# Stick-breaking query and key copy-out: 64-row pieces from PSUM against 128-row moves and SBUF copies

## Chip, cores and metric

The kernel runs on one core of a Trainium2 chip. The metric is the device time of one execution in microseconds (us); the median of the runs is quoted. TensorE is called PE, VectorE DVE, ScalarE ACT, GpSimd POOL, SyncE SP. L689 is line 689 of the kernel before.

## The reference, cut to what matters

One encoder layer: RMSNorm of x (2048 x 1024), one combined projection, three groups of heads, a gate, an output projection, a norm and the residual. The change is in the group of 8 stick-breaking heads of 64 dimensions:

```python
def block(args):                       # 128 queries at a time, all keys
    qb, t0 = args
    z = jnp.einsum('bqhd,bkhd->bhqk', qb, k).astype(jnp.float32) * scale
    strict = key_idx[None, :] < q_idx[:, None]
    log_1mb = jnp.where(strict, jax.nn.log_sigmoid(-z), 0.0)
    between = lax.cumsum(log_1mb, axis=3, reverse=True) - log_1mb
    w = jnp.where(strict, jnp.exp(jax.nn.log_sigmoid(z) + between), 0.0)
    return jnp.einsum('bhqk,bkhd->bqhd', w.astype(v.dtype), v)
```

## The kernel before, in words

PE multiplies fp32r, a rounded fp32 at one pass. To keep fp32 accuracy every operand is split into a rounded high part and the rest (low part), and a product is high x high + high x low + low x high. The kernel goes through stages: norm and transposes, value and gate projections, a memory stage, the stick-breaking stage, a stage that mixes memory attention with the projections for differential attention, differential attention itself, and the output.

The stick-breaking stage is written out by hand. For each head there are 40 **steps** (`SB_STEPS`): four query tiles t of 512 columns, and for each the key blocks kb = 0 to 4t+3 of 128 rows, so 4 + 8 + 12 + 16. The last four blocks of a tile are diagonal: the step works on 512, 384, 256 and 128 columns and adds a mask matmul. So 16 of 40 steps are diagonal. Step i of a head runs on the engines as follows:
- PE, `sb_scores`: two matmuls of up to 512 columns into one PSUM bank, L689 and L690 (and the bf16 mask matmul L692 in a diagonal step).
- ACT: exp (L1088), log (L1093). DVE, `sb_softplus`: L1457, then a rounding to fp32r (CAST, L1460). POOL: the low part (L1699).
- PE, `sb_sums`: two matmuls (L701) that add the running sums onto the bank. ACT: exp (L1100).
- PE, `sb_values`: 2 to 8 matmuls of 65 columns in fp32 (L715). DVE, `sb_add`: one copy (L1471) or two operations (L1474, L1477) that fold the step into `acc`, on the semaphore `sb_acc`.

All engines walk through **slots**: in slot i PE does the scores of step i, the sums of step i-3 and the values of step i-4; ACT the log of i-1, the exp of i and the last exp of i-3; DVE the add of i-5 and the softplus of i-1. The values of step i wait until the add of step i-2 is done, because the two PSUM banks of the values alternate. Steps of the next head follow without a break (`Fori` over heads, `SB_LEAD` = 5 slots ahead).

Between the steps PE projects the queries and keys of the coming tile or head: 512 columns of sequence are one **quarter** n, its 24 matmuls (`project`, L668 to L670) are cut into eighths of three and laid into slots (`SB_PROJECT`, `SB_PART`), the first two eighths in one slot. The result stands in PSUM bank 7: rows 0 to 63 are q, rows 64 to 127 are k. Its **copy-out** before:
- ACT, `sb_stack_hi` (L1107, slot first+7): two moves of 64 rows, q high (scaled) to `sb_ma[0:64]`, k high to `sb_s[64:128]`.
- DVE, `sb_stack_lo` (slot first+8): L1484, q low to `sb_mb[64:128]`, and L1487, k low to `sb_s[0:64]`, both reading PSUM.
- SP, `double_q` (L417): one DMA copies q high to `sb_ma[64:128]`.

`sb_mb[0:64]` is zeroed once (L1504). So a score is `sb_s`ᵀ`sb_ma` + `sb_s`ᵀ`sb_mb`, both with 128 rows: (k low + k high) x q high, and k high x q low plus zeros. There are 4 copy-outs per head, 32 in all. Two of them (quarters 0 and 1 of the first head) stand in the lead, ahead of step 0.

Of the kernel before, what the change touches and what calls it, by code (L numbers as in the profile page):

```python
# [38 lines left out]
P = 128  # L39
# [92 lines left out]
def build(nc, x, mem, positions, w_wide, w_narrow, w_out, g_pre, g_post, g_mem, g_subln,  # L132
          df_lambda, const_sq, const_col, df_blocks_qk, out):
    ctx = ExitStack()
    with ctx:
# [43 lines left out]
        with ExitStack() as first:  # L179
# [104 lines left out]
        def col(k, u, n=1):  # L284
# [10 lines left out]
        pos_in, trig_ch, trig_val, trig_out = sem("pos_in"), sem("trig_ch"), sem("trig_val"), sem("trig_out")  # L295
        sp_ps, sp_act, sp_dve = sem("sp_ps"), sem("sp_act"), sem("sp_dve")
# [3 lines left out]
        sb_zero = sem("sb_zero")  # L300
        sb_v, sb_yout = [sem("sb_v0"), sem("sb_v1")], [sem("sb_yout0"), sem("sb_yout1")]
# [35 lines left out]
        def _(sp):  # L337
# [75 lines left out]

            def double_q(h, n):
                cols = slice(n * TQ, (n + 1) * TQ)
                sp.wait_ge(sp_act, h * 8 + (2 * n + 1))
                sp.dma_start(sb_ma[HD:P, cols].bitcast(F32), sb_ma[0:HD, cols].bitcast(F32)).then_inc(sp_dup[n % 2], 16)  # L417

            def stick(h, more):
                sp.wait_ge(w_lo_ok, h * DC + (C_SB + 1) * DC)  # L420
                sp.dma_start(w_raw_n, w_narrow[h + (C_SB + 1 - C_MK)]).then_inc(w_raw_in, 16)
                for t in range(NT):
                    if t == NT - 1 and more:
                        sp.wait_ge(sb_o, h * N_ST + (1 + SB_STEPS.index((NT - 1, 4, 0))))
                        load_v(h + 1, 0, 4)
                        double_q(h + 1, 1)
# [4 lines left out]
                    if t < 2:  # L431
                        double_q(h, t + 2)
                    elif t == 2 and more:
                        double_q(h + 1, 0)

            load_v(0, 0, 4)
            load_v(0, 4, SB)
            for n in range(2):
                double_q(0, n)
            with sp.Fori(0, SB_H - 1) as h:  # L440
# [157 lines left out]
        def _(pe):  # L598
# [140 lines left out]
            def sb_slot(h, i, more):  # L739
                for ahead, n, at in SB_AT[i]:  # L740
                    if at in SB_PART and (more or not ahead):
# [16 lines left out]
            pe.wait_ge(mm_ka, 4)  # L758
            pe.wait_ge(sb_zero, 1)
            for i in range(SB_LEAD):  # L760
# [24 lines left out]

            pe.wait_ge(sp_act, 8 * SB_H)
            pe.wait_ge(sp_dve, 8 * SB_H)
            for e in X_AT[-1]:
# [163 lines left out]
        def _(act):  # L952
# [148 lines left out]

            def sb_stack_hi(h, n, k, bank=7):

                cols = slice(n % NT * TQ, (n % NT + 1) * TQ)
                act.wait_ge(sp_ps, h * NT + (n + 1))
                dst, src, scale = ((sb_ma[0:HD, cols], ps[0:HD, bank, :], HD ** -0.5), (sb_s[HD:P, cols], ps[HD:P, bank, :], 1.0))[k]
                nc.scalar.activation(dst, src, ACT.Copy, scale=scale).then_inc(sp_act, 1)  # L1107

            def sb_slot(h, i, more):
# [6 lines left out]
                for ahead, n, at in SB_AT[i]:  # L1116
                    if at == SB_HI and (more or not ahead):
                        for k in range(2):
                            sb_stack_hi(h, ahead * NT + n, k)
                for dc in range(DC):  # L1120
# [4 lines left out]
            for q in range(2):  # L1125
                act.wait_ge(vg_out[q], 1 + 32 * 4 * (N_V + N_G))
            for n in range(2):
                for k in range(2):
                    sb_stack_hi(0, n, k, LEAD_BANK[n])
            for i in range(SB_LEAD):  # L1130
# [170 lines left out]
        def _(dve):  # L1301
# [176 lines left out]

            def sb_stack_lo(h, n, k, bank=7):

                cols = slice(n % NT * TQ, (n % NT + 1) * TQ)
                dve.wait_ge(sp_act, h * 8 + (2 * n + 2))
                if k == 0:
                    nc.vector.scalar_tensor_tensor(out=sb_mb[HD:P, cols], in0=ps[0:HD, bank, :], scalar=HD ** -0.5,  # L1484
                                                   in1=sb_ma[0:HD, cols].bitcast(F32), op0=ALU.mult, op1=ALU.subtract).then_inc(sp_dve, 1)
                if k == 1:
                    nc.vector.tensor_tensor(sb_s[0:HD, cols], ps[HD:P, bank, :], sb_s[HD:P, cols].bitcast(F32),  # L1487
                                            ALU.subtract).then_inc(sp_dve, 1)

            def sb_slot(h, i, more):  # L1490
                for ahead, n, at in SB_AT[i]:
                    if at == SB_LO and (more or not ahead):
                        for k in range(2):
                            sb_stack_lo(h, ahead * NT + n, k)
                if i >= 5:
# [7 lines left out]
            dve.wait_ge(trig_out, 32)  # L1503
            nc.vector.memset(sb_mb[0:HD, :].bitcast(F32), 0.0).then_inc(sb_zero, 1)  # L1504
            for n in range(2):
                for k in range(2):
                    sb_stack_lo(0, n, k, LEAD_BANK[n])
            for i in range(SB_LEAD):
# [178 lines left out]
        def _(pool):  # L1687
# [145 lines left out]
```

## Time and profile before

| | |
|---|---|
| median of 3 runs | 1882.38 us (1879.39 to 1884.07) |
| the profiled execution | 1886.26 us |
| its span, first to last instruction | 1884.5 us |
| granted PE clock, mean | 0.979 |
| PE busy | 1785.1 us (95%) |
| DVE, ACT, POOL busy | 1254.9, 1059.4, 608.1 us |
| stick-breaking stage | first score matmul at 383.73 us, last at 1099.2 us |

A profile is one execution; every duration here is of that one. Matmuls overlap in the pipeline, so the time that one costs in a row of them is the distance from its start to the next start, not its listed length. The granted clock has two levels, 1.00 of it is 2.4 GHz and 0.50 is 1.2 GHz. PEld is the loading of a matmul's weights, which normally runs beside the matmul before it.

### The profile page before, as it was taken

To read this page: it belongs to the slowest core of one execution; us is meant where nothing else is said; L and a number is where in the kernel's file an instruction comes from. 1 tells how busy PE (TensorE), PEld (TensorE's weight loads), DVE (VectorE), ACT (ScalarE), POOL (GpSimd) and SP (SyncE) were. 2 spreads that over 40 slices of the span, in tenths; PEclk is the share of its full clock that TensorE was granted. 3 is DMA by queue.
4 is the path that set the end of the run, shared out by engine and by line. 5 is a ranking of instruction groups with operands and counts; after the bars stand their busy time and mean duration, and the time that the engine had idled before them with its cause. 6 is when DMAs were issued, how large, how long until landed. Compare 5 with 4: busy or idle time off the path is not lost.

```text
span 1884.5 us, 34073 instructions
## 1 busy us (share of the span) xinstructions
PE 1785.1 (95%) x11424; PEld 1525.9 (81%) x11424; DVE 1254.9 (67%) x2639; ACT 1059.4 (56%) x2346; POOL 608.1 (32%) x563
## 2 busy tenths in 40 slices
PE   5999999899999999999999999999499999999998
PEld 5999999878888888888888887777377667778886
DVE  6713888768788887778787854344377777754553
ACT  6421112267776676767676643344399999972221
POOL 0000000035454554545555421101057666760000
PEclk9999999999999999999999899999599999999999
DMA  6423223210101010110101013324900414036532
GB/s 220 120 70 112 72 68 112 62 26 13 36 11 33 11 33 11 33 24 21 33 13 36 11 37 122 110 87 114 217 1 29 99 41 84 8 119 230 179 134 79
DMA packets 124464, 135.32 MB, mean 72 GB/s; under 512 B 82512, under 2 KB 95440, under 8 KB 122960
## 3 DMA queue, kind: packets, MB, share of 16 engines
q1 hardware_dynamic: 123744, 130.42, 24.3%
q0 software_dynamic: 624, 3.67, 0.8%
q8 instruction: 54, 0.88, 0.2%
q14 instruction: 42, 0.34, 0.1%
HBM read 87.92 MB, written 41.94 MB: 69 GB/s over the span
## 4 chain that ended last, share of the span: by engine, by line
PE 71%; ACT 10%; DVE 8%; issue 6%; POOL 2%; DMA 2%; SPq 0%; ACTq 0%; DVEq 0%; POOLq 0%
PE ps L715 9%; PE ps L668 6%; PE ps L669 6%; PE ps L670 6%; PE ps L701 5%; PE ps L651 4%; PE ps L653 4%; PE ps L652 4%; PE ps L917 3%; PE ps L919 3%; PE ps L918 3%; ACT p L1201 3%; PE ps L886 3%; PE ps L690 3%; PE ps L689 3%
## 5 line engine op out<-in xcount | busy, mean ns | idle before, releaser
L1699 POOL TENSOR_TENSOR ring_r<-ring,sp_hi 128x512 fp32r<-128x512 f32 (+1 forms) x320 | 360.6, 1127 | 383.6 <-DVE sp_hi L1460 383.6
L715 PEld LDWEIGHTS ps<-v,ring 128*128 128x128 f32 x2176 | 287.0, 193 | 46.6 <-DVE acc L1477 16.1
L715 PE MATMUL ps<-v,ring 128*128 128x65 f32 x2176 | 284.7, 270 | 15.6 <-DVE acc L1477 8.9
L1088 ACT ACTIVATE ring<-ps 128x512 f32<-128x512 f32 (+1 forms) x320 | 171.1, 535 | 193.3 <-PE ps L690 108.5
L651 PE MATMUL ps<-w_hl,ht_hi 128*128 128x256 f32 x768 | 213.6, 278 | 0.7 <-DVE w_hl L1304 0.6
L652 PE MATMUL ps<-w_hl,ht_hi 128*128 128x256 f32 x768 | 213.3, 278 | 0.0
L653 PE MATMUL ps<-w_hl,ht_lo 128*128 128x256 f32 x768 | 213.3, 278 | 0.0
L1579 DVE TENSOR_REDUCE small<-ps 128x1 f32<-128x1024 f32 (+4 forms) x192 | 169.0, 907 | 60.4 <-PE ps L847 49.1
L1457 DVE SCALAR_TENSOR_TENSOR ring<-ring,ps 128x512 f32<-128x512 f32 (+1 forms) x320 | 192.1, 600 | 21.6 <-ACT ring L1093 18.4
L668 PE MATMUL ps<-ht_hi,w_hl 128*128 128x512 f32 x448 | 201.2, 449 | 3.2 <-DVE sb_s L1487 2.3
L1729 POOL TENSOR_TENSOR p<-p 128x1024 f32<-128x1024 f32 (+4 forms) x96 | 165.3, 1735 | 116.7 <-ACT p L1210 116.7
L1201 ACT ACTIVATE p<-ps,small 128x1024 f32<-128x1024 f32 (+4 forms) x192 | 164.5, 864 | 35.7 <-DVE small L1583 35.3
L1093 ACT ACTIVATE ring<-ring 128x512 f32<-128x512 f32 (+1 forms) x320 | 181.3, 566 | 0.8
L1100 ACT ACTIVATE ring<-ps 128x512 f32<-128x512 f32 (+1 forms) x320 | 170.5, 533 | 17.1 <-PE ps L701 15.1
L669 PE MATMUL ps<-ht_lo,w_hl 128*128 128x512 f32 x448 | 177.0, 395 | 0.0
L670 PE MATMUL ps<-ht_hi,w_hl 128*128 128x512 f32 x448 | 176.4, 394 | 0.0
L886 PE MATMUL ps<-at,v 128*64 128x128 f32 x1088 | 152.9, 280 | 0.0
L1474 DVE SCALAR_TENSOR_TENSOR acc<-ps,acc 128x256 f32<-128x256 f32 (+3 forms) x288 | 108.7, 378 | 65.6 <-PE ps L715 62.2
L651 PEld LDWEIGHTS ps<-w_hl,ht_hi 128*128 128x128 f32 x768 | 144.6, 188 | 1.2 <-DVE ring L1437 1.0
L652 PEld LDWEIGHTS ps<-w_hl,ht_hi 128*128 128x128 f32 x768 | 144.7, 188 | 0.0
L653 PEld LDWEIGHTS ps<-w_hl,ht_lo 128*128 128x128 f32 x768 | 144.2, 188 | 0.0
L886 PEld LDWEIGHTS ps<-at,v 128*64 128x64 f32 x1088 | 114.5, 136 | 28.6 <-issue 26.8
(200 smaller groups left out, 3771.3 us busy)
## 6 DMA issues: line engine op xcount, KB each, us to landing
xb<-in_x SPq DMA_DIRECT2D x16, 512.0 KB, 4.0
gate_scr<-ring SPq DMA_DIRECT2D x64, 128.0 KB, 1.8
cs<-rot_scr SPq DMA_DIRECT2D x32, 256.0 KB, 3.9
gb<-gate_scr SPq DMA_DIRECT2D x16, 512.0 KB, 3.7
yb<-y_scr SPq DMA_DIRECT2D x16, 512.0 KB, 4.6
xr<-in_x SPq DMA_DIRECT2D x16, 512.0 KB, 4.3
out_y<-ob SPq DMA_DIRECT2D x16, 512.0 KB, 2.9
w_raw<-in_w_narrow SPq DMA_DIRECT2D x15, 512.0 KB, 4.3
```

The costliest lines, as they stand in the source:

```text
L651: pe.matmul(dst, ht_hi[:, dc, s:s + P], w_hi(WIDE, dc), start=(dc == 0), stop=False)
L652: pe.matmul(dst, ht_hi[:, dc, s:s + P], w_lo(WIDE, dc), start=False, stop=False)
L653: mm = pe.matmul(dst, ht_lo[:, dc, s:s + P], w_hi(WIDE, dc), start=False, stop=(dc == DC - 1))
L668: pe.matmul(ps[:, bank, :], w_hi(NARROW, dc), ht_hi[:, dc, cols], start=(dc == 0), stop=False)
L669: pe.matmul(ps[:, bank, :], w_hi(NARROW, dc), ht_lo[:, dc, cols], start=False, stop=False)
L670: mm = pe.matmul(ps[:, bank, :], w_lo(NARROW, dc), ht_hi[:, dc, cols], start=False, stop=(dc == DC - 1))
L715: mm = pe.matmul(ps[:, 4 + i % 2, j * (HD + 1):(j + 1) * (HD + 1)], ring[:, 4 + i % 2, j * P:(j + 1) * P], v1[:, kb, :], start=True, stop= ...
L886: mm = pe.matmul(ps[0:HD, 7, o0:o0 + P], v, at[:, G % 3, n * P:(n + 1) * P], start=(kb == 0), stop=(kb == row))
L1093: nc.scalar.activation(ring[:, i % 4, j0 * P:], ring[:, i % 4, j0 * P:], ACT.Ln, bias=1.0).then_inc(sb_ln, 1)
L1201: nc.scalar.activation(dst, df_ps(j)[:, 0:keys], ACT.Exp, bias=bias, scale=-1.0, accum_out=total).then_inc(df_e, 1)
L1457: nc.vector.scalar_tensor_tensor(out=sp_, in0=sp_, scalar=Z_MAX, in1=ps[:, Z_BANK[i % 5], j0 * P:], op0=ALU.min, op1=ALU.max).then_inc(sb_ ...
L1699: nc.gpsimd.tensor_tensor(ring_r[:, i % 4, j0 * P:], ring[:, i % 4, j0 * P:], sp_hi[:, i % 4, j0 * P:].bitcast(F32), ALU.subtract).then_in ...
```

## The change

The projection's columns are swapped, so bank 7 holds k in rows 0 to 63 and q in rows 64 to 127. The copy-out becomes:
- ACT, `sb_raw` (slot first+7): one move of 128 rows to the new SBUF tile `kq` (one buffer), with a scale per row (1 for k, 1/8 for q). Bank 7 is free after it.
- DVE, `sb_top` (next slot): one rounding of 128 rows, `kq` to `sb_ma`: k high in rows 0 to 63, q high in rows 64 to 127.
- POOL, `sb_rest`: one difference of 128 rows, `kq - sb_ma` to `sb_mb`: k low, q low. It stands ahead of POOL's own difference of that step.
- SP, `spread`: k high to `sb_s[64:128]`; after POOL, k low to `sb_s[0:64]`; after both have landed, q high over k high in `sb_ma[0:64]`.

The second score matmul takes rows 64 to 127 alone, since `sb_mb[0:64]` now holds k low. The eighths go one to a slot, and each quarter begins one slot earlier, so that its last eighth stays where it was and the copy-out comes one slot earlier. The weight splits move one slot (two for the last pair). PE waits on `sp_dup` at 48 per quarter, which stands for all three DMAs.

```diff
-SB_PROJECT = ((0, 2, 1), (0, 3, 11), (1, 0, 21), (1, 1, 31), (1, 2, 41))
+SB_PROJECT = ((0, 2, 0), (0, 3, 10), (1, 0, 20), (1, 1, 30), (1, 2, 40))
-SB_PART = {0: (0, 1), 1: (2,), 2: (3,), 3: (4,), 4: (5,), 5: (6,), 6: (7,)}
-SB_HI, SB_LO = 7, 8
-SB_SPLIT = (12, 13, 14, 15, 16, 17, 21, 22)
+SB_RAW, SB_HI = DC - 1, DC
+SB_SPLIT = (11, 12, 13, 14, 15, 16, 19, 20)
...
-            def double_q(h, n):
-                cols = slice(n * TQ, (n + 1) * TQ)
-                sp.wait_ge(sp_act, h * 8 + (2 * n + 1))
-                sp.dma_start(sb_ma[HD:P, cols].bitcast(F32), sb_ma[0:HD, cols].bitcast(F32)).then_inc(sp_dup[n % 2], 16)
+            def spread(h, n):
+                cols = slice(n % NT * TQ, (n % NT + 1) * TQ)
+                landed, before = sp_dup[n % 2], n // 2 * 48
+                sp.wait_ge(sp_top, h * NT + (n + 1))
+                sp.dma_start(sb_s[HD:P, cols].bitcast(F32), sb_ma[0:HD, cols].bitcast(F32)).then_inc(landed, 16)
+                sp.wait_ge(sp_rest, h * NT + (n + 1))
+                sp.dma_start(sb_s[0:HD, cols].bitcast(F32), sb_mb[0:HD, cols].bitcast(F32)).then_inc(landed, 16)
+                sp.wait_ge(landed, h * 96 + (before + 32))
+                sp.dma_start(sb_ma[0:HD, cols].bitcast(F32), sb_ma[HD:P, cols].bitcast(F32)).then_inc(landed, 16)
...
-                    n = i // N_ST * NT + t + 1
-                    pe.wait_ge(sp_act, h * 8 + 2 * n)
-                    pe.wait_ge(sp_dve, h * 8 + 2 * n)
-                    pe.wait_ge(sp_dup[t % 2], h * 32 + 16 * (i // N_ST * 2 + t // 2 + 1))
+                    pe.wait_ge(sp_dup[t % 2], h * 96 + 48 * (i // N_ST * 2 + t // 2 + 1))
...
                 pe.matmul(z, sb_s[:, kb * P:(kb + 1) * P], sb_ma[:, cols], start=True, stop=False)
-                mm = pe.matmul(z, sb_s[:, kb * P:(kb + 1) * P], sb_mb[:, cols], start=False, stop=True)
+                mm = pe.matmul(z, sb_s[HD:P, kb * P:(kb + 1) * P], sb_mb[HD:P, cols], start=False, stop=True)
...
-                        if at == 0:
-                            k = ahead * NT + n
-                            pe.wait_ge(sp_act, h * 8 + 2 * k)
-                            pe.wait_ge(sp_dve, h * 8 + 2 * k)
-                        project(h + (C_SB + ahead), n, 7, sp_ps, SB_PART[at])
+                        if at == 0:
+                            pe.wait_ge(sp_raw, h * NT + (ahead * NT + n))
+                        project(h + (C_SB + ahead), n, 7, sp_ps, (at,))
...
-            def sb_stack_hi(h, n, k, bank=7):
-
-                cols = slice(n % NT * TQ, (n % NT + 1) * TQ)
+            def sb_raw(h, n, bank=7):
+                if n:
+                    act.wait_ge(sp_rest, h * NT + n)
                 act.wait_ge(sp_ps, h * NT + (n + 1))
-                dst, src, scale = ((sb_ma[0:HD, cols], ps[0:HD, bank, :], HD ** -0.5), (sb_s[HD:P, cols], ps[HD:P, bank, :], 1.0))[k]
-                nc.scalar.activation(dst, src, ACT.Copy, scale=scale).then_inc(sp_act, 1)
+                nc.scalar.activation(kq[:], ps[:, bank, :], ACT.Copy, scale=kq_scale).then_inc(sp_raw, 1)
...
-            def sb_stack_lo(h, n, k, bank=7):
+            def sb_top(h, n):
...
+                dve.wait_ge(sp_raw, h * NT + (n + 1))
+                nc.vector.tensor_copy(sb_ma[:, cols], kq[:]).then_inc(sp_top, 1)
...
+            def sb_rest(h, n):
+
+                cols = slice(n % NT * TQ, (n % NT + 1) * TQ)
+                pool.wait_ge(sp_top, h * NT + (n + 1))
+                pool.sem_inc(pool_go, 1)
+                nc.gpsimd.tensor_tensor(sb_mb[:, cols], kq[:], sb_ma[:, cols].bitcast(F32), ALU.subtract).then_inc(sp_rest, 1)
...
-    narrow += [head("sb_q", "sb_k", h) for h in range(SB_H)]
+    narrow += [head("sb_k", "sb_q", h) for h in range(SB_H)]
```

## Rows read from the trace of the kernel before

**Rows 1.** The page: busy time by engine, and the chain that ended last.
```profile
PE 1785.1 (95%) x11424; PEld 1525.9 (81%) x11424; DVE 1254.9 (67%) x2639; ACT 1059.4 (56%) x2346; POOL 608.1 (32%) x563
...
PE 71%; ACT 10%; DVE 8%; issue 6%; POOL 2%; DMA 2%; SPq 0%; ACTq 0%; DVEq 0%; POOLq 0%
```

**Rows 2.** Busy time by window: span, PE, PEld, DVE, ACT, POOL, clock, DMA, GB/s.
```profile
568.00:662.00 94.00, 91.96 (x572) 79.22 (x571) 75.55 (x181) 65.39 (x142) 46.85 (x42) 1.00 0.10 22
...
1063.00:1073.00 10.00, 10.00 (x40) 9.17 (x41) 6.63 (x19) 3.92 (x11) 4.29 (x4) 0.51 0.01 2
```

**Rows 3.** Timeline of PE, two steps without projection: start, us, what.
```profile
538.58 0.40 PE L701 MATMUL ps<-sp_hi,negtri 128*128 128x512 f32 x1
538.81 0.40 PE L701 MATMUL ps<-ring_r,negtri 128*128 128x512 f32 x1
...
540.64 0.40 PE L701 MATMUL ps<-ring_r,negtri 128*128 128x512 f32 x1
541.52 1.11 PE L715 MATMUL ps<-v,ring 128*128 128x65 f32 x8 [0.48 <-DVE acc L1471]
```

**Rows 4.** Timeline of DVE at the same copy-out.
```profile
539.60 0.68 DVE L1484 SCALAR_TENSOR_TENSOR sb_mb<-ps,sb_ma 64x512 fp32r<-64x512 f32 x1 [0.91 <-ACT sb_s L1107]
...
541.04 0.42 DVE L1471 COPY acc<-ps 128x256 f32<-128x256 f32 x1
```

**Rows 5.** Waits of PE and PEld, 360 to 1106: total us, times, longest.
```profile
PEld ps L692 <- issue: 14.0, 64, 0.3
PE ps L715 <- DVE acc L1477: 8.9, 16, 0.7
PE ps L715 <- DVE acc L1471: 6.7, 15, 0.5
```

**Rows 6.** Groups by line and shape: busy us, mean ns, idle before.
```profile
L1699 POOL TENSOR_TENSOR ring_r<-ring,sp_hi 128x512 fp32r<-128x512 f32 x224 | 289.9, 1294 | 299.3 <-DVE sp_hi L1460 299.3
...
L1460 DVE CAST sp_hi<-ring 128x512 fp32r<-128x512 f32 x224 | 96.6, 431 | 7.7
```

**Rows 7.** What touches `sb_ma`: ns min/median/max, first and last start in us.
```profile
L689 PE MATMUL ps<-sb_ma,sb_s x320: 221/397/774, 383.7 to 1099.2; 128*128 128x512 f32 x128, 128*128 128x256 f32 x32
L1107 ACT ACTIVATE sb_ma<-ps x32: 579/586/594, 378.5 to 1056.7; 64x512 fp32r<-64x512 f32 x32
...
DMA to landing us min/median/max: 2.2/2.2/2.5
```

**Rows 8.** Timeline of PE where memory attention begins 64-row matmuls.
```profile
1181.70 0.39 PE L670 MATMUL ps<-ht_hi,w_hl 128*128 128x512 f32 x1
1182.02 0.39 PE L800 MATMUL ps<-w_hl,qm_hi 64*128 64x256 f32 x2
1182.24 0.29 PE L801 MATMUL ps<-w_hl,qm_hi 64*128 64x256 f32 x2
1182.36 0.29 PE L802 MATMUL ps<-w_hl,qm_lo 64*128 64x256 f32 x2
```

**Rows 9.** Timeline of PE in differential attention, shapes 128*64 and 128*128.
```profile
1489.54 0.60 PE L886 MATMUL ps<-at,v 128*64 128x128 f32 x4
1490.07 0.73 PE L847 MATMUL ps<-df_k,df_q 128*128 128x512 f32 x2
1490.64 0.60 PE L870 MATMUL ps<-ident,p 128*128 128x128 f32 x4
```

**Rows 10.** Timeline of POOL and DVE in the last head.
```profile
1081.70 1.29 POOL L1699 TENSOR_TENSOR ring_r<-ring,sp_hi 128x512 fp32r<-128x512 f32 x1 [0.46 <-DVE sp_hi L1460]
...
1082.48 0.80 DVE L1460 CAST sp_hi<-ring 128x512 fp32r<-128x512 f32 x1
```

**Rows 11.** Timeline of the lead and of the first head up to step 12.
```profile
386.72 0.47 PE L668 MATMUL ps<-ht_hi,w_hl 128*128 128x512 f32 x1 [2.30 <-DVE sb_s L1487]
...
402.94 0.59 ACT L1107 ACTIVATE sb_ma<-ps 64x512 fp32r<-64x512 f32 x1
...
410.90 0.40 PE L689 MATMUL ps<-sb_ma,sb_s 128*128 128x512 f32 x1
```

More of the change, by code:

```diff
@@ L199, in build @@
                 sp_hi = sb("sp_hi", [P, 4, TQ], F32R, a)
+                kq = sb("kq", [P, TQ], F32, a)
             with ExitStack() as a:
@@ L232, in build @@
         gsub_b = small[:, 64:128]
+        kq_scale = small[:, 62:63]
         lam_in = small[:, 128:256]
@@ L295, in build @@
         pos_in, trig_ch, trig_val, trig_out = sem("pos_in"), sem("trig_ch"), sem("trig_val"), sem("trig_out")
-        sp_ps, sp_act, sp_dve = sem("sp_ps"), sem("sp_act"), sem("sp_dve")
+        sp_ps, sp_raw, sp_top, sp_rest = sem("sp_ps"), sem("sp_raw"), sem("sp_top"), sem("sp_rest")
         sp_dup = [sem("sp_dup0"), sem("sp_dup1")]
@@ L299, in build @@
             sem("sb_" + n) for n in ("z", "e", "ln", "sp", "hi", "lo", "cum", "w", "o", "acc", "ch"))
-        sb_zero = sem("sb_zero")
         sb_v, sb_yout = [sem("sb_v0"), sem("sb_v1")], [sem("sb_yout0"), sem("sb_yout1")]
@@ L425, in stick @@
                         load_v(h + 1, 0, 4)
-                        double_q(h + 1, 1)
+                        spread(h, NT + 1)
                         sp.wait_ge(sb_o, h * N_ST + (1 + N_ST))
@@ L430, in stick @@
                     sp.dma_start(y_rows[t][:, :, bass.ts(h, HD)], acc[:, t % 2]).then_inc(sb_yout[t % 2], 16)
[L431 to L434, printed above, removed]
+                    if t < 2 or t == 2 and more:
+                        spread(h, t + 2)
             load_v(0, 0, 4)
@@ L438, in _ @@
             for n in range(2):
-                double_q(0, n)
+                spread(0, n)
             with sp.Fori(0, SB_H - 1) as h:
@@ L740, in sb_slot @@
                 for ahead, n, at in SB_AT[i]:
-                    if at in SB_PART and (more or not ahead):
+                    if at < DC and (more or not ahead):
                         if at == 0:
-                            k = ahead * NT + n
-                            pe.wait_ge(sp_act, h * 8 + 2 * k)
-                            pe.wait_ge(sp_dve, h * 8 + 2 * k)
-                        project(h + (C_SB + ahead), n, 7, sp_ps, SB_PART[at])
+                            pe.wait_ge(sp_raw, h * NT + (ahead * NT + n))
+                        project(h + (C_SB + ahead), n, 7, sp_ps, (at,))
                 if more or i < N_ST:
@@ L758, in _ @@
             pe.wait_ge(mm_ka, 4)
-            pe.wait_ge(sb_zero, 1)
             for i in range(SB_LEAD):
@@ L784, in x_exchange @@
                 pe.matmul(ps[:, X_PAIRED, :], rotperm[:], ring[:, X_SRC, :], start=True, stop=True).then_inc(df_px, 1)
-            pe.wait_ge(sp_act, 8 * SB_H)
-            pe.wait_ge(sp_dve, 8 * SB_H)
+            pe.wait_ge(sp_raw, NT * SB_H)
             for e in X_AT[-1]:
@@ L1116, in sb_slot @@
                 for ahead, n, at in SB_AT[i]:
-                    if at == SB_HI and (more or not ahead):
-                        for k in range(2):
-                            sb_stack_hi(h, ahead * NT + n, k)
+                    if at == SB_RAW and (more or not ahead):
+                        sb_raw(h, ahead * NT + n)
                 for dc in range(DC):
@@ L1126, in _ @@
                 act.wait_ge(vg_out[q], 1 + 32 * 4 * (N_V + N_G))
+            act.wait_ge(const_ok, 7)
             for n in range(2):
-                for k in range(2):
-                    sb_stack_hi(0, n, k, LEAD_BANK[n])
+                sb_raw(0, n, LEAD_BANK[n])
             for i in range(SB_LEAD):
@@ L1322, in _ @@
             nc.vector.memset(v1[:, :, HD:HD + 1], 1.0).then_inc(lam_ch, 1)
+            nc.vector.memset(kq_scale[0:HD], 1.0).then_inc(const_ok, 1)
+            nc.vector.memset(kq_scale[HD:P], HD ** -0.5).then_inc(const_ok, 1)
             nc.vector.memset(eps_col, EPS).then_inc(df_scale, 1)
@@ L1477, in sb_add @@
                 nc.vector.tensor_tensor(a, o[:, :, 0:HD], a, ALU.subtract).then_inc(sb_acc, 1)
-            def sb_stack_lo(h, n, k, bank=7):
+            def sb_top(h, n):
                 cols = slice(n % NT * TQ, (n % NT + 1) * TQ)
[L1482 to L1488, printed above, removed]
+                dve.wait_ge(sp_raw, h * NT + (n + 1))
+                nc.vector.tensor_copy(sb_ma[:, cols], kq[:]).then_inc(sp_top, 1)
             def sb_slot(h, i, more):
                 for ahead, n, at in SB_AT[i]:
-                    if at == SB_LO and (more or not ahead):
-                        for k in range(2):
-                            sb_stack_lo(h, ahead * NT + n, k)
+                    if at == SB_HI and (more or not ahead):
+                        sb_top(h, ahead * NT + n)
                 if i >= 5:
@@ L1503, in _ @@
             dve.wait_ge(trig_out, 32)
-            nc.vector.memset(sb_mb[0:HD, :].bitcast(F32), 0.0).then_inc(sb_zero, 1)
             for n in range(2):
-                for k in range(2):
-                    sb_stack_lo(0, n, k, LEAD_BANK[n])
+                sb_top(0, n)
             for i in range(SB_LEAD):
@@ L1692, in _, with stick @@
                 nc.gpsimd.dma_start(mk_raw[k], w_narrow[k]).then_inc(mk_in, 16)
-            with pool.Fori(0, SB_H) as h:
+            def sb_rest(h, n):
[3 more added lines that the diff above has]
+                nc.gpsimd.tensor_tensor(sb_mb[:, cols], kq[:], sb_ma[:, cols].bitcast(F32), ALU.subtract).then_inc(sp_rest, 1)
+            def stick(h, more):
                 for i in range(N_ST):
+                    for ahead, n, at in SB_AT[i + 1]:
+                        if at == SB_HI and (more or not ahead):
+                            sb_rest(h, ahead * NT + n)
                     j0 = SB_STEPS[i % N_ST][2]
@@ L1700, in _ @@
                                             sp_hi[:, i % 4, j0 * P:].bitcast(F32), ALU.subtract).then_inc(sb_lo, 1)
+            for n in range(2):
+                sb_rest(0, n)
+            with pool.Fori(0, SB_H - 1) as h:
+                stick(h, True)
+            stick(SB_H - 1, False)
             for f in range(len(X_D)):
@@ L1788, with head @@
     kv = np.asarray(w_mem_kv)[0]
-    def head(q, k, h):
-        return np.concatenate([part[q][:, h * HD:(h + 1) * HD], part[k][:, h * HD:(h + 1) * HD]], axis=1)
+    def head(first, second, h):
+        return np.concatenate([part[n][:, h * HD:(h + 1) * HD] for n in (first, second)], axis=1)
     narrow = [kv[:, c * P:(c + 1) * P] for c in range(4)]
-    narrow += [head("sb_q", "sb_k", h) for h in range(SB_H)]
+    narrow += [head("sb_k", "sb_q", h) for h in range(SB_H)]
     narrow += [part["m_q"][:, k * P:(k + 1) * P] if kind == "m" else head("df_q", "df_k", k)
```

## The prediction

> **What bounds the kernel now.** I read the page first: PE is busy 95% of the span and the chain that ended last runs 71% through PE [rows 1]. That is an average over stages, so the windows of the stick-breaking stage come next: in a plain stretch of 94 us PE is busy 91.96, DVE 75.55, ACT 65.39 and POOL 46.85 us, at the full granted clock [rows 2]. PE sets the pace there. A microsecond of ACT, DVE or POOL work counts only if PE waits for it, and a microsecond added to PE's own row of matmuls counts in full.
>
> The timeline shows what PE's row consists of. A matmul of 512 columns holds it for 0.23 us: that far apart start the two sums (538.58 and 538.81) [rows 3]. One step later the values start not 0.23 but 0.88 us behind the second sum (540.64 to 541.52), because they wait for DVE's add [rows 3]. That is the stall of a copy-out. DVE's side of it: it sat idle 0.91 us until ACT's second 64-row move was done, then ran L1484 and L1487, and only at 541.04 began the add (L1471) for which PE waited [rows 4]. From 538.69 (539.60 less 0.91) to 541.04 DVE was held for 2.35 us. The list of waits has 31 such waits of PE on the two add lines [rows 5], for 32 copy-outs.
>
> **What the change takes off PE's path.** At 0.88 less 0.23, 0.65 us each, the 31 waits are worth 20 us. The new hold on DVE: the wait for ACT falls by the second move, 0.59 [rows 7], from 0.91 to 0.32; the rounding of 128x512 takes 0.43 [rows 6]. It reads and writes SBUF like the CAST L1460, and one such CAST that began inside a POOL difference took 0.80 us and ended 0.29 after POOL (1083.28 against 1082.99) [rows 10]. Here the rounding can begin inside POOL's difference of the step before, whose length is 1.29 [rows 6]. The worst hold is then about 0.32 + 0.9 + 0.43 = 1.65 us, at least 0.7 less than 2.35 and so more than the stall of 0.65. I take all 20 us; the ends are 20 and 0.
>
> **What costs nothing, and what hides it.** ACT does one move of 512 columns instead of two (0.59 us less, 32 times); DVE loses about 0.9 us of work per copy-out and the zeroing of `sb_mb`. Neither sets the pace [rows 2], so this counts only through the stall. POOL gains 32 differences of 1.29 us [rows 6], 41 us in a stage where it is about half busy; a difference that comes late is needed by PE three slots later. If that cover went, the sums would wait up to 1.3 us at a copy-out. The eighths are the same 24 matmuls per quarter, and one per slot instead of two in the first slot moves 0.7 us of PE from one slot to the next. The two added memsets of one column are in the setup. SP issues two more DMAs per quarter, and its third waits for the other two; behind it in SP's queue stand the store of the next tile (at least 8 steps away), and for quarter 1 the second part of the next head's values, which waits for the head's last value matmul anyway.
>
> The new chain is longer for PE, though: move 0.59, rounding 0.43 to 1.3, difference 1.29, two DMA round trips of 2.2 each [rows 6, 7], 6.7 to 7.6 us against 1.2 us of moves, 1.4 us of DVE work and a DMA of 2.2 beside it. The tightest place is quarter 2, needed at step 12. In the first head that step begins at 410.90 [rows 11]; ACT's move began at 402.94 [rows 11], and even if it began no earlier now (it is one slot earlier), the last DMA lands at 409.6 to 410.5. That is in time by a little, and the longer slots below give it more. Cost 0, at worst 8 heads x 1 us.
>
> **The lead.** Before, the first score starts at 383.7 [rows 7] and the next eighth is held until 386.72, of which 2.30 us is a wait for DVE [rows 11]. New: ACT's first move can begin at 378.5 as before [rows 7], and move, rounding, difference and two round trips end near 385.4, so the first score is 1.7 us later, while the second move, right behind the second projection (383.7), frees bank 7 near 384.3, and an eighth fills part of the gap. I take -1 us, between -3 and +2.
>
> **What the change adds to PE.** The second score matmul now uses 64 rows, and every matmul around it uses 128. The trace of before has no such pair here, but two later stages change PE's shape. Where memory attention starts, the last 128-row projection matmul L670 is followed by the 64-row L800 after 0.32 us instead of 0.23: +0.09. Then L800 to L801 takes 0.22 us where L801 to L802, the same pair of 256 columns, takes 0.12: +0.10 [rows 8]. So the step into 64 rows costs 0.19 us, a pause and then the weight load that is normally hidden. The other direction I read from differential attention, where 128*64 is followed by 128*128: two L847 of 512 columns take 0.57 us to the next matmul (1490.07 to 1490.64) where 2 x 0.23 is 0.46: +0.11, rounded to 0.10 as on the way in [rows 9]; with the same pause of 0.09 the way back costs 0.19 too. (A wait on a semaphore is not the reason: the sums wait on one in every step and still come 0.23 apart.)
>
> The Trainium skill, page TensorEngine Tiling (Array Packing), section Key Properties, says that a change of tiling mode drains TensorE. By a pause of that kind alone, without the weight load, the sum below would have 58 us instead of 109.
>
> A plain step now has the way in and the way back to L701: 0.38 us. In a diagonal step the way back lands on the bf16 mask matmul L692, whose weight load is not hidden now either (0.22 us of idle in each of 64 [rows 5]), so I add only the pause: 0.28 us. The 8 heads have 24 x 8 = 192 plain and 16 x 8 = 128 diagonal steps: 192 x 0.38 + 128 x 0.28 = 73 + 36 = 109 us. The ends: pauses alone, 320 x 0.18 = 58 us; both parts everywhere, 320 x 0.38 = 122 us; and 0 if no change of shape takes place. I take 109, since the nearest rows have both parts. With 0.38 us more per step DVE, ACT and POOL also get more room, which speaks once more for the stall going.
>
> **Sum.** 109 - 20 - 1 = +88 us. The profiled execution took 1886.26 us, 1.8 around a span of 1884.5, and lies 3.9 above the median; +88 makes it 1974, and the median 1882.4 becomes 1970.
>
> **The rivals.**
> - **Only the pause.** The weight load of the 64-row matmul is pulled ahead after all, as weights for other rows of the array might be. 58 - 20 - 1 = +37: 1919 us. Against it: L800's first distance to L801 shows the load in the open [rows 8].
> - **The stall stays.** POOL's added difference and the rounding block one another, the adds come as late as before, and the 20 us are not won: 109 - 1 = +108, 1990 us. For it: the CAST of 0.80 us [rows 10]. Against it: the smaller hold and the longer slots.
> - **Faster: the 64-row matmul costs what the 128-row one did.** The place is the distances L689 to L690 to the sums; if they stay at 0.23 us, the kernel gains 20 + 1 us: 1861. It decides as soon as a change of shape costs under 21 us / 640 = 0.03 us. Against it stand [rows 8, 9], each over 0.09. The Trainium skill, page TensorE: Matmul & The Clock Gate, section Why this matters for your kernels, says that a single matmul of small K takes the same time as one of K = 128; by that the time is the 1861 of this rival.
> - **The last head's clock.** With no projection left, the clock fell to 0.51 for 10 us there [rows 2]. If the added pauses make it stay low to the stage's end, some 32 us run at half speed and the 22 steps in it have 8 us more to double: +40 on the forecast, 2010 us.
>
> **How the numbers follow.** A measurement of this kernel can tell about 0.3%, 5.6 us, from no change. Chances: the forecast 0.62 (its own range is 1950 to 1985, from the weight loads in diagonal steps, the lead and the DMA chain), only the pause 0.13, the stall stays 0.12, faster 0.08, the clock 0.05. The range of 8 in 10 takes in the first three: from 1914 (pauses alone, the lead at -3, and the last head's clock dip of 10 us cured, which is worth up to 5) to 2005 (122 us, no stall won). Faster by over 0.3%: 0.08. Within 0.3%: 0.02, for prices of a change of shape near 0.03 us. Slower: 0.90.
>
> **What would show it.** In the changed profile: L690's successor as a 64*128 matmul, with distances of about 0.32 us from L689 to it, 0.42 to the first sum and 0.33 to the second; idle time of PEld before these weight loads put down to "issue", as before L886 and L800 now; a plain slot without projection near 2.2 us instead of 1.83; the waits of L715 on the adds gone. POOL's new group of 32 at 1.29 us and the rounding at 0.43 to 1.3 us. The forecast is wrong if the distances stay at 0.23, if L715 still waits 31 times for DVE, or if PE stands before step 12 for the third DMA.

## The result, and the profile after

The changed kernel takes **1960.63 us** (median; 1958.4 to 1961.8) against 1882.98 (1879.08 to 1890.55) for the kernel before beside it: ratio **1.0415** [1.0399, 1.0431], 78 us slower. The profiled execution took 1961.26 us with a span of 1959.5, 75.0 more than the span before. Line numbers are now those of the changed kernel, whose sums stay at L701 and values at L715.

The page of the changed kernel, busy time by engine and the chain that ended last:

```profile
PE 1878.8 (96%) x11424; PEld 1513.0 (77%) x11424; DVE 1230.2 (63%) x2608; ACT 1053.8 (54%) x2314; POOL 648.3 (33%) x595
...
PE 81%; ACT 6%; DVE 5%; issue 3%; DMA 2%; POOL 2%; SPq 1%; ACTq 0%; DVEq 0%; POOLq 0%
```

DVE and ACT do less and POOL 40 us more than before [rows 1]. PE has the same 11424 matmuls, is busy 94 us longer, and holds 81% of the chain instead of 71%. Windows of the changed kernel (span, PE, PEld, DVE, ACT, POOL, clock, DMA share, GB/s): a plain stretch of the stage, and the last head.

```profile
586.00:680.00 94.00, 94.00 (x504) 69.48 (x504) 64.21 (x155) 58.81 (x123) 45.77 (x40) 1.00 0.14 31
...
1130.00:1145.00 15.00, 15.00 (x90) 11.58 (x89) 12.45 (x32) 11.50 (x24) 9.49 (x8) 1.00 0.13 27
1145.00:1160.00 15.00, 15.00 (x84) 11.15 (x83) 13.03 (x30) 12.14 (x24) 8.21 (x7) 1.00 0.05 10
1160.00:1175.00 15.00, 15.00 (x88) 11.34 (x87) 12.81 (x28) 11.32 (x21) 9.04 (x7) 1.00 0.01 2
```

In 94 us PE issues 504 matmuls where it issued 572 [rows 2], and yet it is listed as busy all the time: the pauses lie under the modelled ends of the matmuls. The busy share looks perfect and hides the loss; the starts show it. A timeline of PE, a step without projection and the start of a diagonal one:

```profile
529.66 0.47 PE L689 MATMUL ps<-sb_ma,sb_s 128*128 128x512 f32 x1
530.06 0.50 PE L690 MATMUL ps<-sb_mb,sb_s 64*128 64x512 f32 x1
530.49 0.50 PE L701 MATMUL ps<-sp_hi,negtri 128*128 128x512 f32 x1
530.83 0.39 PE L701 MATMUL ps<-ring_r,negtri 128*128 128x512 f32 x1
531.06 1.00 PE L715 MATMUL ps<-v,ring 128*128 128x65 f32 x8
...
532.65 0.40 PE L689 MATMUL ps<-sb_ma,sb_s 128*128 128x512 f32 x1
532.97 0.50 PE L690 MATMUL ps<-sb_mb,sb_s 64*128 64x512 f32 x1
533.40 0.23 PE L692 MATMUL ps<-sb_mask,ident_b 128*128 128x128 bf16 x1
533.44 0.47 PE L701 MATMUL ps<-sp_hi,negtri 128*128 128x512 f32 x1
...
538.60 0.38 PE L690 MATMUL ps<-sb_mb,sb_s 64*128 64x256 f32 x1
538.92 0.23 PE L692 MATMUL ps<-sb_mask,ident_b 128*128 128x128 bf16 x1
```

The step into 64 rows takes 0.32 us (532.65 to 532.97) instead of 0.23, the 64-row matmul holds PE 0.43 us (530.06 to 530.49), and the first sum behind it 0.34. (The 0.40 of the first line contains what follows the values before it.) The columns themselves cost what they did: from a 64-row matmul of 512, 384, 256 and 128 columns to its mask PE takes 0.43, 0.37, 0.31 and 0.25 us in the middle heads, 0.06 for each 128 columns; with 128 rows it was 0.24, 0.18 and 0.12 for the first three, the same slope. What came on top is 0.19 in each of these three. The waits of PE and PEld, 360 to 1180 us (total, times, longest):

```profile
PEld ps L690 <- issue: 93.7, 302, 0.4
...
PEld ps L701 <- issue: 37.0, 152, 0.2
...
PEld ps L692 <- issue: 13.7, 64, 0.2
...
PEld ps L689 <- DMA sb_ma<-sb_ma: 0.5, 1, 0.5
```

Two new lines put PEld's idle time before the weights of L690 and L701 down to "issue": loads no longer pulled ahead. In the kernel before, L690's load began 0.23 us ahead of its matmul (538.11 and 538.34); in the changed kernel both are listed from 406.96 on in the diagonal step shown here:

```profile
406.96 0.18 PEld L690 LDWEIGHTS ps<-sb_mb,sb_s 64*128 64x128 f32 x1 [0.25 <-issue]
406.96 0.38 PE L690 MATMUL ps<-sb_mb,sb_s 64*128 64x256 f32 x1
```

The 31 waits of PE's L715 on the adds [rows 5] are gone. The new copy-out, as what touches `kq` (ns min/median/max, first and last start):

```profile
L1102 ACT ACTIVATE kq<-ps,small x32: 681/682/687, 379.0 to 1131.4; 128x512 f32<-128x512 f32 x32
L1479 DVE CAST sb_ma<-kq x32: 426/428/448, 379.9 to 1132.2; 128x512 fp32r<-128x512 f32 x32
L1687 POOL TENSOR_TENSOR sb_mb<-kq,sb_ma x32: 1271/1282/1291, 380.6 to 1132.8; 128x512 fp32r<-128x512 f32 x32
```

Rounding and difference never blocked one another. The last of the three DMAs of the tightest quarter was issued at 407.32; with the 2.2 us of landing [rows 7] it is there at 409.5, and step 12 begins 2.5 us later:

```profile
407.32 0.46 SPq L422 DMA_DIRECT2D sb_ma<-sb_ma  x1
...
412.01 0.40 PE L689 MATMUL ps<-sb_ma,sb_s 128*128 128x512 f32 x1
```

**Where the 75 us are**, by the first score matmul of each head in both timelines: the first score comes 2.6 us later (383.73 to 386.32), head 0 is 7.6 longer, heads 1 to 6 take 100.67 us each instead of 90.2, 6 x 10.47 = 62.8, the last head is 2.9 longer, and what follows is 1 shorter: 2.6 + 7.6 + 62.8 + 2.9 - 1 = 74.9.

One of the middle heads: 24 plain steps at 0.39, 12 diagonal ones at 0.29 and 4 of 128 columns at 0.24 add 9.4 + 3.4 + 1.0 = 13.8 us; the copy-out stalls that are gone take off 3.2, by the distances of the steps where they lay; 10.6 are left, against 10.47 measured.

### The profile page after: what moved, and what is told of

The parts are those of the page before. It is cut to its first block, busy times and chain, and to the rows that moved or that the text cites. A ratio compares the mean times of both kernels' runs of the same rounds, so it can differ in the third digit from the quotient of the medians.

```text
span 1959.5 us, 34072 instructions
## 1 busy us (share of the span) xinstructions
PE 1878.8 (96%) x11424; PEld 1513.0 (77%) x11424; DVE 1230.2 (63%) x2608; ACT 1053.8 (54%) x2314; POOL 648.3 (33%) x595
## 4 chain that ended last, share of the span: by engine, by line
PE 81%; ACT 6%; DVE 5%; issue 3%; DMA 2%; POOL 2%; SPq 1%; ACTq 0%; DVEq 0%; POOLq 0%
PE ps L715 12%; PE ps L701 9%; PE ps L690 6%; PE ps L671 6%; PE ps L672 5%; PE ps L673 5%; PE ps L654 4%; PE ps L656 4%; PE ps L655 4%; PE ps L689 3%; PE ps L913 3%; PE ps L915 3%; PE ps L914 3%; PE ps L882 3%; ACT p L1195 3%
## 5 line engine op out<-in xcount | busy, mean ns | idle before, releaser
L715 PEld LDWEIGHTS ps<-v,ring 128*128 128x128 f32 x2176 | 286.9, 191 | 19.6 <-DVE acc L1473 0.3
L715 PE MATMUL ps<-v,ring 128*128 128x65 f32 x2176 | 279.0, 268 | 0.1
L690 PE MATMUL ps<-sb_mb,sb_s 64*128 64x512 f32 (+1 forms) x320 | 147.8, 462 | 0.0
L701 PE MATMUL ps<-sp_hi,negtri 128*128 128x512 f32 (+1 forms) x320 | 146.2, 457 | 0.0
```

The costliest lines, as they stand in the source:

```text
L690: mm = pe.matmul(z, sb_s[HD:P, kb * P:(kb + 1) * P], sb_mb[HD:P, cols], start=False, stop=True)
L701: mm = pe.matmul(ps[:, Z_BANK[i % 5], j0 * P:TQ], negtri[:], part[:, i % 4, j0 * P:TQ], start=False, stop=True, skip_group_check=True)
L715: mm = pe.matmul(ps[:, 4 + i % 2, j * (HD + 1):(j + 1) * (HD + 1)], ring[:, 4 + i % 2, j * P:(j + 1) * P], v1[:, kb, :], start=True, stop= ...
```

## The experiments

The theory: changing TensorE's shape twice per step costs some 110 us, and the new copy-out by itself is a gain. Rivals: the longer copy-out chain or the order of single eighths is what costs; the price belongs to the 64-row matmul itself and not to the change of shape; POOL's added difference holds DVE up. All ratios are against the kernel before on the same chip (its median is 1882.18 us beside experiments 1 to 4 and 1883.74 beside 5 to 7).

**1. The 64-row matmul alone, in the kernel before.** Rows 0 to 63 of `sb_mb` are zeros there, so nothing else changes.

```diff
-mm = pe.matmul(z, sb_s[:, kb * P:(kb + 1) * P], sb_mb[:, cols], start=False, stop=True)
+mm = pe.matmul(z, sb_s[HD:P, kb * P:(kb + 1) * P], sb_mb[HD:P, cols], start=False, stop=True)
```

> The kernel before with one edit: the second score matmul takes rows 64 to 127 alone (the zero rows are left out, so the result is the same). Theory, the change of PE's shape is the whole cost: per plain step about 0.39 us more and per diagonal step 0.28, 110 us in all, less the stall at the copy-outs as far as the slower steps hide it (0 to 26 us): 1967 to 1993 us. Distances: first to second score matmul 0.33 instead of 0.23, second to first sum 0.42, first to second sum 0.34. Rival, the cost comes with the new copy-out (POOL's added difference, the rounding that waits for POOL, three DMAs): nothing of that is in here, so 1883 us and distances of 0.23.

Measured: 1967.74 us, ratio 1.0446 [1.0412, 1.0479]. One edit of one line makes all of the loss and more. Its waits, 360 to 1180 us:

```profile
PEld ps L690 <- issue: 89.3, 294, 0.4
...
PEld ps L701 <- issue: 37.2, 153, 0.2
...
PEld ps L715 <- DVE acc L1477: 5.3, 15, 0.5
...
PE ps L715 <- DVE acc L1477: 1.4, 7, 0.2
```

The two "issue" lines are those of the changed kernel. And the stall of the old copy-out is nearly gone without any new copy-out (15.6 us over 31 waits before [rows 5], 1.4 over 7 now): the longer slots hide it. What the new copy-out still brings at this pace is not shown: 1.0446 less 1.0415 would be 6 us, but the two intervals overlap.

**2. The change without its 64-row matmul.** Both score matmuls have 128 rows again. For that `sb_mb[0:64]` is zeroed once, POOL writes the low parts over `kq`, and a fourth DMA brings q low to `sb_mb[64:128]`.

```diff
...
-sp.dma_start(sb_s[0:HD, cols].bitcast(F32), sb_mb[0:HD, cols].bitcast(F32)).then_inc(landed, 16)
-sp.wait_ge(landed, h * 96 + (before + 32))
+sp.dma_start(sb_s[0:HD, cols].bitcast(F32), kq[0:HD, :]).then_inc(landed, 16)
+sp.dma_start(sb_mb[HD:P, cols].bitcast(F32), kq[HD:P, :]).then_inc(landed, 16)
+sp.wait_ge(landed, h * 128 + (before + 48))
...
-mm = pe.matmul(z, sb_s[HD:P, kb * P:(kb + 1) * P], sb_mb[HD:P, cols], start=False, stop=True)
+mm = pe.matmul(z, sb_s[:, kb * P:(kb + 1) * P], sb_mb[:, cols], start=False, stop=True)
...
-act.wait_ge(sp_rest, h * NT + n)
+act.wait_ge(sp_dup[(n - 1) % 2], h * 128 + ((n - 1) // 2 * 64 + 48))
...
-nc.gpsimd.tensor_tensor(sb_mb[:, cols], kq[:], sb_ma[:, cols].bitcast(F32), ALU.subtract).then_inc(sp_rest, 1)
+nc.gpsimd.tensor_tensor(kq[:].bitcast(F32R), kq[:], sb_ma[:, cols].bitcast(F32), ALU.subtract).then_inc(sp_rest, 1)
...
```

> The changed kernel without the change of shape: the second score matmul on all 128 rows, with rows 0 to 63 of its moving operand zeroed once as before. For that POOL's difference is written in place over the copy tile, and a fourth DMA takes the low part of q to its rows. Theory: the cost of 110 us goes and the copy-out's gain stays, 20 to 26 us from the 31 waits on DVE's add: 1855 to 1863 us, faster than both kernels, with the values matmul no longer waiting for the add, although the steps run at the old pace of 1.83 us. Rival, the new copy-out holds DVE or POOL as long as the old one at that pace: 1880 to 1886 us and about 31 waits again. Rival, the copy-out chain itself is what made the changed kernel slow: near 1960 us.

Measured: **1863.08 us**, ratio 0.9893 [0.9868, 0.9919]: faster than both kernels, and 98 us less than the change as it was made. A middle head takes 88.0 us. Its plain step (the sums here are of a diagonal one), and its waits:

```profile
408.74 0.40 PE L690 MATMUL ps<-sb_ma,sb_s 128*128 128x512 f32 x1
408.97 0.39 PE L691 MATMUL ps<-sb_mb,sb_s 128*128 128x512 f32 x1
409.20 0.34 PE L702 MATMUL ps<-sp_hi,negtri 128*128 128x384 f32 x1
```

```profile
PEld ps L702 <- POOL ring_r L1700: 9.4, 20, 0.9
...
PE ps L702 <- POOL ring_r L1700: 3.5, 12, 0.8
```

All distances are 0.23 us again. Of the waits of the values on the adds one of 0.2 us is left; a smaller one has come instead: POOL's own difference now stands behind the copy-out's, and the sums wait for it in 12 places.

**3. The order alone, in the kernel before.** The old copy-out with single eighths.

```diff
-SB_PROJECT = ((0, 2, 1), (0, 3, 11), (1, 0, 21), (1, 1, 31), (1, 2, 41))
+SB_PROJECT = ((0, 2, 0), (0, 3, 10), (1, 0, 20), (1, 1, 30), (1, 2, 40))
-SB_PART = {0: (0, 1), 1: (2,), 2: (3,), 3: (4,), 4: (5,), 5: (6,), 6: (7,)}
+SB_PART = {at: (at,) for at in range(DC)}
-SB_SPLIT = (12, 13, 14, 15, 16, 17, 21, 22)
+SB_SPLIT = (11, 12, 13, 14, 15, 16, 19, 20)
```

> The kernel before with the changed order of work alone: one eighth per slot, each quarter one slot earlier, and with it the old copy-out one slot earlier. Theory: the stall comes from DVE's hold of 2.35 us, which is the same, so most of the 31 waits stay: 1875 to 1886 us. Rival, the two eighths in one slot and the place of the copy-out make the stall: the gain of 20 to 26 us comes from here, 1857 to 1863 us.

Measured: 1900.13 us, ratio 1.0097 [1.0069, 1.0126], slower; I had expected no difference. Waits 360 to 1180 us, and the windows of its last head:

```profile
PEld ps L715 <- DVE acc L1477: 35.8, 31, 1.3
...
PE ps L715 <- DVE acc L1477: 16.8, 24, 0.9
...
PE ps L701 <- POOL ring_r L1699: 7.0, 23, 0.8
```

```profile
1068.00:1078.50 10.50, 9.10 (x56) 7.49 (x55) 8.13 (x19) 8.87 (x18) 4.77 (x4) 1.00 0.12 26
1078.50:1102.40 23.90, 23.90 (x92) 21.47 (x91) 15.08 (x38) 11.88 (x26) 9.88 (x9) 0.50 0.03 6
```

Every wait on an add now names the two-operation add (L1477); before, 15 of 31 named the single copy L1471 [rows 5]. A copy-out one slot earlier meets other work of DVE, and sums wait too. By the distances of the affected steps the stalls are some 37 us where they were 20 by the same count, and the stretch at half clock grew from 10 to 24 us, worth some 7. That sums to 24; this profile's span is 21.6 above that of before.

**4. Twice as many 64-row matmuls, the same changes of shape.** Each 512-column one is cut into two of 256.

```diff
-pe.matmul(z, sb_s[:, kb * P:(kb + 1) * P], sb_ma[:, cols], start=True, stop=False)
-mm = pe.matmul(z, sb_s[HD:P, kb * P:(kb + 1) * P], sb_mb[HD:P, cols], start=False, stop=True)
+pe.matmul(z, sb_s[:, kb * P:(kb + 1) * P], sb_ma[:, cols], start=True, stop=True, skip_group_check=True)
+for half in range(2 if j0 == 0 else 1):
+    w = 256 if j0 == 0 else TQ - j0 * P
+    c0 = t * TQ + j0 * P + half * 256
+    mm = pe.matmul(ps[:, Z_BANK[i % 5], j0 * P + half * 256:j0 * P + half * 256 + w],
+                   sb_s[HD:P, kb * P:(kb + 1) * P], sb_mb[HD:P, c0:c0 + w], start=False, stop=True, skip_group_check=True)
```

> The changed kernel with the 64-row matmul of every 512-column step cut into two of 256 columns, one behind the other: the same columns and the same number of changes of shape, but 224 more 64-row matmuls and weight loads. Theory, the price is per change of shape: the second half follows the first after 0.11 to 0.12 us and the time stays at 1957 to 1968 us. Rival, each 64-row matmul or its weight load is slow by itself by about 0.2 to 0.29 us: 45 to 65 us more, 2005 to 2026 us.

Measured: 1960.04 us, ratio 1.041 [1.0369, 1.0452]; the changed kernel has 1.0415. PE's timeline:

```profile
532.25 0.40 PE L689 MATMUL ps<-sb_ma,sb_s 128*128 128x512 f32 x1
532.57 0.38 PE L693 MATMUL ps<-sb_mb,sb_s 64*128 64x256 f32 x1
532.79 0.28 PE L693 MATMUL ps<-sb_mb,sb_s 64*128 64x256 f32 x1
533.00 0.23 PE L697 MATMUL ps<-sb_mask,ident_b 128*128 128x128 bf16 x1
```

0.32 us in and 0.43 for both halves together, as with one matmul, although PE and PEld have 224 instructions more. The price is per change of shape. One thing I had expected did not come: the second half follows the first after 0.22 us, not 0.11 to 0.12, and the mask follows the second half after another 0.21. The 256 columns of a half take 0.12 where no shape changes [rows 8], so the 0.19 that the 64-row matmul has on top falls in two parts, about 0.1 behind the first 64-row matmul and about 0.1 ahead of the next 128-row one. The step into 64 rows then costs about 0.1 before it and 0.1 behind, and the way back to a sum the same.

**5 to 7. What of the change the gain of experiment 2 needs.** Each starts from experiment 2. Fifth: the old order (`SB_PROJECT`, `SB_PART`, `SB_SPLIT` of the kernel before). Sixth: POOL's copy-out difference behind the step's own. Seventh: that difference on DVE, behind the rounding.

```diff
-SB_PROJECT = ((0, 2, 0), (0, 3, 10), (1, 0, 20), (1, 1, 30), (1, 2, 40))
+SB_PROJECT = ((0, 2, 1), (0, 3, 11), (1, 0, 21), (1, 1, 31), (1, 2, 41))
+SB_PART = {0: (0, 1), 1: (2,), 2: (3,), 3: (4,), 4: (5,), 5: (6,), 6: (7,)}
...
```

> The new copy-out on 128 rows (as in e2) in the old order of work: two eighths in a quarter's first slot, every quarter one slot later, the weight splits in their old slots. Theory, after e3 (where the new order alone cost 18 us): the gain of e2 comes from the copy-out's shorter hold of DVE, and the old place is at least as good for it: 1852 to 1866 us, no waits of the values matmul on DVE's add. Rival, the new order is what the short copy-out needs, one eighth in the slot of the tightest wait: 1870 us or more, with waits of the values or sums back.

Measured: 1872.23 us, ratio 0.995 [0.9936, 0.9965], above the range of the theory and in that of the rival, but the waits are others than the rival named: the scores wait, for a DMA. Waits (360 to 1110 us) and the rounding among what touches `kq`:

```profile
PEld ps L691 <- DMA sb_ma<-sb_ma: 11.6, 8, 1.6
PE ps L691 <- DMA sb_ma<-sb_ma: 10.6, 9, 2.6
```

```profile
L1482 DVE CAST sb_ma<-kq x32: 427/1346/1451, 379.2 to 1047.4; 128x512 fp32r<-128x512 f32 x32
```

The chain of copies is late by one slot, and PE stands at step 12 for the third DMA, 9.4 us in all by distances. The rounding, 0.43 us in the changed kernel, has a median of 1.35 here: the one in the first head began at 402.65, inside a POOL difference (402.42 to 403.70), and ended at 403.99. The Trainium skill, page SBUF — State Buffer, section Who interferes with whom, says that where a DVE and a GpSimd operation contend for the port pair that they share, the second one blocks fully until the first is done. These times agree with such a hold in kind: the rounding ended only after the difference, by 0.29 us, which is less than the 0.43 that it takes alone.

```diff
-for ahead, n, at in SB_AT[i + 1]:
-    if at == SB_HI and (more or not ahead):
-        sb_rest(h, ahead * NT + n)
...
+for ahead, n, at in SB_AT[i + 1]:
+    if at == SB_HI and (more or not ahead):
+        sb_rest(h, ahead * NT + n)
```

The lines taken out stand ahead of the step's own difference, those put in behind it.

> e2 with POOL's difference of the copy-out behind the step's own difference instead of ahead of it. In e2 PE waits 12 times for POOL before the sums (3.5 us; 4.7 us by the distances at steps 10 and 30). Theory, those waits come from the copy-out's 1.28 us on POOL: they go, 1855 to 1861 us. Rival, the next step's difference is then late instead and PE waits there as long: 1860 to 1866 us, the waits one step on. Rival, the DMAs start 1.8 us later and the scores of quarter 2 wait for the third: 8 waits of up to 1 us, 1863 to 1872 us.

Measured: 1883.52 us, ratio 0.9999 [0.9987, 1.0011]: the whole gain is lost, and the time is above every range that I had named. The last rival had the wait for the third DMA right and its price too low. Waits (360 to 1110 us), PE's timeline at step 12 of the second head, and windows behind that step and behind the same step two and four heads later:

```profile
PEld ps L690 <- DMA sb_ma<-sb_ma: 16.5, 9, 2.0
...
PE ps L690 <- DMA sb_ma<-sb_ma: 12.5, 9, 1.5
```

```profile
500.75 0.40 PE L674 MATMUL ps<-ht_hi,w_hl 128*128 128x512 f32 x1
502.68 0.60 PE L690 MATMUL ps<-sb_ma,sb_s 128*128 128x512 f32 x1 [1.53 <-DMA sb_ma<-sb_ma]
```

```profile
503.00:506.00 3.00, 3.00 (x13) 2.83 (x12) 0.01 (x1) 1.80 (x4) 0.00 (x0) 0.50 0.00 0
...
683.80:687.20 3.40, 3.40 (x13) 3.21 (x14) 0.00 (x0) 1.80 (x4) 0.00 (x0) 0.51 0.00 0
868.20:871.00 2.80, 2.80 (x10) 2.32 (x10) 2.07 (x5) 0.95 (x4) 0.32 (x1) 0.50 0.00 0
```

The scores start 1.93 us after the last projection matmul instead of 0.23: 1.7 us per head, 13.4 in all. In three of the heads (the second, fourth and sixth) the granted clock then halves, to its level of 1.2 GHz; by the mean clock of 14 us windows around them (0.88, 0.76, 0.88) that is worth 1.7 + 3.4 + 1.7 = 6.8 us. 13.4 and 6.8 are the 20 us between 1863.08 and 1883.52.

```diff
+dve.wait_ge(sp_top, h * NT + (n + 1))
+nc.vector.tensor_tensor(kq[:].bitcast(F32R), kq[:], sb_ma[:, cols].bitcast(F32), ALU.subtract).then_inc(sp_rest, 1)
```

These stand in `sb_top` behind the rounding, and POOL's calls of `sb_rest` go.

> e2 with the copy-out's difference on DVE, behind the rounding, instead of POOL. POOL is then as loaded as before. Theory, DVE's hold sets the stall: the difference of 128x512 with both inputs in SBUF takes 0.69 us alone and up to 1.3 more if it begins inside a POOL difference, so the hold is back at about 2 us and part of the 20 us is lost: 1868 to 1885 us, waits of the values on the add again, none of the sums on POOL. Rival, DVE has room for it: 1855 to 1862 us, and the difference on POOL was of no use.

Measured: 1876.94 us, ratio 0.9965 [0.995, 0.998], inside the expected range. Part of the waits that the change removes comes back, those on DVE's adds. That none of the sums would wait for POOL was wrong: there are more of these waits (21, in experiment 2 there were 12), as POOL's own difference waits for DVE:

```profile
PE ps L702 <- POOL ring_r L1699: 7.3, 21, 0.8
PE ps L716 <- DVE acc L1475: 2.8, 14, 0.2
```

Taken together, with 128-row matmuls throughout: the old copy-out takes 1882 us in its own order and 1900 in single eighths; the new one 1872 and 1863. The order that hurts the old copy-out is the one that the new one needs.

## Why the prediction came out as it did

The direction, the cause and the range held; of the 10 us between 1970 and 1960.63 several terms have a share.

- **The change of shape**, +109: right, in kind and size. By the distances 192 x 0.39 + 96 x 0.29 + 32 x 0.24 = 110 us, against 0.38 and 0.28 taken from stages where other shapes meet [rows 8, 9]. Experiment 1 shows that this edit alone makes the loss, experiment 2 that the kernel is faster without it. The guess that the mask's exposed weight load does not come on top held too (0.29, not 0.39). "Only the pause" falls: pauses alone would make 58 us, and PEld's new idle time before the loads of L690 and of the first sum shows loads in the open. The split that the prediction read from [rows 8], a pause before the first 64-row matmul and as much again behind it, is what experiment 4 shows. A drain at every change of tiling mode is what the Trainium skill states in TensorEngine Tiling (Array Packing), Key Properties; the later starts agree. How much of the 110 us is a drain and how much the loading of weights no run separates further.
- **The stall**, -20: the step mis-sized. In heads 1 to 6 the steps where it lay give back 3.2 us each, about 25 over the stage. I had read it from the distance of the last sum to the values, 0.65 us a wait; the run of eight value matmuls behind a stall is itself 0.1 us longer (1.11 listed [rows 3] against 1.00), and other steps of a copy-out were late too. That the new hold on DVE is short enough was right, as experiment 2 shows at the old pace, but in the changed kernel it was hardly tested: experiment 1 hides the old stall as well, so that this term came true there owes as much to the longer slots. "The stall stays" falls.
- **The lead**, -1: about 0 instead. The first score comes 2.6 us later, not 1.7; head 0 is 2.9 shorter than a middle head's 10.5 would have it. Not all of that is the gap that I thought an eighth would fill. In the kernel before, the granted clock was at 0.50 behind the wait in the lead, with 0.83 and 0.82 in the 2 us on either side, which costs some 1.7 us; in the changed kernel it is 1.00 there. ACT's move took 0.68 us, not 0.59, which I had from the 64-row move with one scale. The window of the kernel before:

```profile
388.00:390.00 2.00, 2.00 (x7) 1.43 (x6) 0.00 (x0) 0.07 (x1) 1.27 (x1) 0.50 0.12 47
```

- **The last head's clock**: I had put its cure into the low end alone and its growth among the rivals. It was cured: 1.00 in all of the last head, where 10.2 us stood at 0.51 [rows 2], worth 5. In the last head before, PE was also idle for some 3 us outside that dip, and part of the price fell into this. Of its ledger some 2 us stay unassigned.
- **The DMA chain**, 0: right for this kernel, with 2.5 us of margin. The earlier copy-out, and POOL's difference ahead of its own, are enough for it: in experiment 2, at the old pace, the last DMA of that quarter lands at 407.90 and step 12 begins at 408.74. The longer slots only widen this. Experiments 5 and 6 show what it costs when one or the other goes: 9 and 13 us.
- **POOL's 32 differences**, 0: right here (no wait of PE on them), while at the faster pace of experiment 2 the sums wait for POOL, 4.7 us by the distances. The rounding at 0.43 us was never blocked; experiment 5 shows that it can be.
- **The faster rival** (1861 us) had the price of everything but the shape nearly right: with 128 rows 1863. Its condition, a change of shape under 0.03 us, did not hold. What the Trainium skill says in TensorE: Matmul & The Clock Gate, Why this matters for your kernels, is that a matmul of small K takes the time of a large one. The trace agrees for the columns (0.06 us per 128 of them with 64 rows as with 128); the loss of this kernel lies at the two edges of the 64-row matmul.
- **The low end of the range** was added up 2 us too high: 1882 + 58 - 20 - 3 - 5 is 1912, not 1914. Nothing hangs on it.

The experiment that failed most plainly was the third: I took the order for neutral, and it is not. That the two-operation add in the way is the reason is read from its waits and not tried alone. Not tried either: the chain of three DMAs made shorter in the changed kernel, and 64-row matmuls of several steps put together so that the shape changes less often.

## What to carry to other kernels

A matmul that used fewer rows than its neighbours was no saving here, on a path that TensorE sets: count the changes of shape, price each by the distances between starts at a place in the trace where shapes already meet, and keep zero rows in if they avoid the change. Try a bundle of edits in its parts: here a copy-out that gains 1% was buried under one slice that costs 4%, and its order is good or bad only together with the copies that it feeds. A chain of dependent DMAs is free only as long as it has margin before its first use (2.5 us in the changed kernel, 0.8 in experiment 2); note that margin before anything starts the chain later or makes the slots above it shorter.

## What the hardware did that I had not expected

- TensorE is listed as busy for 94.00 of 94 us while it does 12% fewer matmuls (504 for 572): the pause and the exposed load show in PEld's idle time ("issue") and in the starts, not in PE's busy share.
- The price of the two changes of shape in a step hardly varies: 0.10 us on the distance into the 64-row matmul, 0.19 on the distance from it to the next matmul, and 0.10 more behind the first sum where no bf16 mask stands between. Only with 128 columns is the middle part 0.14. It is the same for one 64-row matmul and for two halves, and with two halves the 0.19 shows as 0.1 behind the first and 0.1 behind the second.
- In the sixth experiment, a wait of PE of 1.7 us in every head was followed in three of the eight heads by the granted clock at 0.50 for some 3 us or more, in a stage that otherwise ran at 1.00. In the fifth, with waits of 1.1 to 1.3 us at the same step, the clock stayed at 1.00; in the second experiment, with no wait of the scores, sums or values above 0.9 us, the whole stage ran at 1.00.
